# Token mix of a hybrid decoder layer: three branches and their merge as one stage instead of four

### Which function is being tuned?

```python
def ssm_branch(u, h0_re, h0_im, a_re, a_im, log_step, b_re, b_im, c_re, c_im, d_skip, w_glu, b_glu):
    ...
    ab_re, ab_im, bb_re, bb_im = ssm_discretise(a_re, a_im, log_step, b_re, b_im)
    bu_re = jnp.einsum('gnc,btgc->btgn', bb_re, uf)
    bu_im = jnp.einsum('gnc,btgc->btgn', bb_im, uf)
    ...
    p_re, p_im, h_re, h_im = lax.associative_scan(
        complex_affine_combine, (a_r, a_i, bu_re, bu_im), axis=1)
    ...
    y = (jnp.einsum('gcn,btgn->btgc', c_re.astype(f32), h_re)
         - jnp.einsum('gcn,btgn->btgc', c_im.astype(f32), h_im)
         + d_skip.astype(f32) * uf).reshape(nb, t, SSM_WIDTH)
    z = jax.nn.gelu(y)
    out = z * jax.nn.sigmoid(z @ w_glu.astype(f32) + b_glu.astype(f32))
    return out.astype(u.dtype), h_re[:, -1], h_im[:, -1]

def gmlp_branch(u, v, ln_g, ln_b, w_s, b_s):
    vn = layer_norm(v, ln_g, ln_b)
    ...
    s = (jnp.einsum('hts,bcshd->bcthd', w, vh)
         + jnp.transpose(b_s[:, :cl])[None, None, :, :, None])
    return u * s.reshape(nb, t, GMLP_WIDTH), vn

def pool_branch(xp, past, start_pos, w_pool, scale):
    ...
    d = (jnp.concatenate(means, axis=-1) - xf[:, POOL_PAST:]).reshape(
        nb, t, POOL_GROUPS, POOL_GROUP_CH)
    y = jnp.einsum('btgc,gcd->btgd', d, w_pool.astype(f32)).reshape(nb, t, POOL_WIDTH)
    y = y * scale.astype(f32)
    return y.astype(xp.dtype), xf[:, -POOL_PAST:].astype(xp.dtype)

def token_mix(x, st_re, st_im, st_pool, start_pos, p):
    proj = x @ p['w_in']
    ...
    y_a, h_re, h_im = ssm_branch(proj[..., :o1], ...)
    y_b, v_rows = gmlp_branch(jax.nn.gelu(proj[..., o1:o2]), jax.nn.gelu(proj[..., o2:o3]), ...)
    y_c, pool_buf = pool_branch(proj[..., o3:o4], st_pool, start_pos, p['pool_w'], p['pool_scale'])
    gates = jax.nn.sigmoid(proj[..., o4:].reshape(nb, t, N_BRANCH, D_MODEL) + p['b_gate'])
    merged = (gates[:, :, 0] * (y_a @ p['w_br_ssm'])
              + gates[:, :, 1] * (y_b @ p['w_br_gmlp'])
              + gates[:, :, 2] * (y_c @ p['w_br_pool']))
    return merged @ p['w_o'], h_re, h_im, v_rows, pool_buf
```

### Which lines change?

Scan, gating, pooling and merge become one stage (`mix`), in which each engine's program interleaves them. Ten of twenty pooling pieces (four groups by five column tiles) go between the projection of u and the scan, with the window sums on GpSimd; the other ten pieces and the 17 gating blocks go between the eight chains of the scan. The gating's inverse root and its affine part move to GpSimd (a power instead of ScalarE's square root). The full-precision u goes to memory and comes back when the scan is over. The sample columns of the scan, part of the second half's chains before, get matmuls of their own behind the chains. The first 20 merge steps (branches 1 and 2 of two output groups) run between the parts of skip, GELU and GLU; the weights of a merge group come as one contiguous block. The gate's product is stored in the order of the scan, and the merge reads it so. The first three up-projection weights are loaded in the `ffn` stage instead of the merge.

```diff
-    w_in = dram("w_in", [L, 128, KC, INC], "ExternalInput")
-    w_br = dram("w_br", [L, 128, 10, D], "ExternalInput")
+    w_in = dram("w_in", [L, 128, KC, O4], "ExternalInput")
+    w_m = dram("w_m", [L, KC, 128, 34, 128], "ExternalInput")
...
-    us = [nc.dram_tensor(f"us{i}", [8, 512, 144], BF16, kind="Internal").ap() for i in range(2)]
+    us = nc.dram_tensor("us", [8, 512, 272], BF16, kind="Internal").ap()
+    ufd = dram("ufd", [128, 4, 8, 272], "Internal")
...
+    def ssm_u_load_sp(l):
+        for n in (6, 7):
+            uf_out[n % 2].wait_ge(sp, (l, n))
+        gm_dve.wait_ge(sp, (l, "yb", NB - 1))
+        gm_pool.wait_ge(sp, (l, "vb", NB - 1))
+        po_mm.wait_ge(sp, (l, "y", 3, 4))
+        for g in range(2):
+            po_out[g].wait_ge(sp, (l, 3))
+        for cc in range(4):
+            sp.dma_start(out=z[:, cc], in_=ufd[:, cc]).then_inc(
+                z_in.h, z_in.tick((l, "z") if cc == 3 else None, 16))
...
+    def ssm_y_back(l, n):
+        for g2 in range(2):
+            ys_out[g2].wait_ge(sp, (l, n))
+        if n == 0:
+            ssm_mm.wait_ge(sp, (l, "ys"))
+        if n >= 2:
+            ssm_scan.wait_ge(sp, (l, "z", n - 2))
+        for gi in range(8):
+            sp.dma_start(out=ysb[n % 2][16 * gi:16 * gi + 16],
+                         in_=ys[n, gi].rearrange("(t c) j -> c t j", c=16)).then_inc(
+                y_in[n % 2].h, y_in[n % 2].tick((l, n) if gi == 7 else None, 16))
...
+    def gmlp_proj_pe(l, b):
+        c0 = b * 128
+        if b == 0:
+            win_in["g"].wait_ge(pe, (l, "w"))
+            po_act.wait_ge(pe, (l, "x", 1, 4))
+            po_act.wait_ge(pe, (l, "y", 1, 4))
+        else:
+            gm_act.wait_ge(pe, (l, "vg", b - 1))
+        for cc in range(2):
             for k in range(KC):
+                i_ = pe.matmul(pg[:, cc * 128:(cc + 1) * 128], win_g[:, k, cc * 128:(cc + 1) * 128],
+                               xb[:, k, c0:c0 + 128], start=k == 0, stop=k == KC - 1)
+        for k in range(KC):
+            i_ = pe.matmul(pg[:, 256:512], xb[:, k, c0:c0 + 128], win_g[:, k, 256:512], start=k == 0,
+                           stop=k == KC - 1)
+        i_.then_inc(gm_mm.h, gm_mm.tick((l, "v", b)))
...
+    def gmlp_mix_pe(l, b):
+        wsel = 1 if b == NB - 1 else 0
+        if b == 0:
+            gm_dve.wait_ge(pe, (l, "wtm"))
+        gm_pool.wait_ge(pe, (l, "vb", b))
+        if b > 0:
+            gm_dve.wait_ge(pe, (l, "sb", b - 1))
+        for h in range(4):
+            i_ = pe.matmul(pss(b)[64 * (h % 2):64 * (h % 2) + 64, (h // 2) * 128:(h // 2) * 128 + 128],
+                           vbl[b % 3][:, h * 64:h * 64 + 64], wtm[:, wsel, h, :], start=True, stop=True)
+        i_.then_inc(gm_mm.h, gm_mm.tick((l, "s", b)))
...
+    def gmlp_stats_dve(l, b):
+        gm_act.wait_ge(dve, (l, "vg", b))
+        gm_step(dve.bn_stats(stt6, vgl[b % 3]), 0)
+        if b > 1:
+            gm_dve.wait_ge(dve, (l, "n", b - 2))
+            gm_pool.wait_ge(dve, (l, "rs", b - 2))
+        gm_step(dve.bn_aggr(mvl[b % 2], stt6), 0, (l, "mv", b))
...
+    def gmlp_norm_dve(l, b):
+        gm_pool.wait_ge(dve, (l, "rs", b))
+        if b > 1:
+            gm_pool.wait_ge(dve, (l, "vb", b - 2))
+        gm_step(dve.tensor_scalar(vnl[b % 2], vgl[b % 3], mvl[b % 2][:, 0:1], rsl[b % 2][:, 0:1], ALU.subtract,
+                                  ALU.mult), 0, (l, "n", b))
...
+    def gmlp_out_dve(l, b):
+        c0 = b * 128
+        bso = BC_BSS if b == NB - 1 else BC_BSP
+        bct_in.wait_ge(dve, (l, "bct"))
+        gm_mm.wait_ge(dve, (l, "s", b))
+        gm_step(dve.tensor_tensor(ts_, pss(b), bct[:, bso:bso + 256], ALU.add), 0, (l, "sb", b))
+        gm_act.wait_ge(dve, (l, "ug", b))
+        gm_step(dve.tensor_tensor(yb[:, :, c0:c0 + 128], ts_.rearrange("p (a b) -> p a b", a=2), ugl[b % 4], ALU.mult),
+                0, (l, "yb", b))
...
+    def gmlp_rs_pool(l, b):
+        gm_dve.wait_ge(pool, (l, "mv", b))
+        if b > 1:
+            gm_dve.wait_ge(pool, (l, "n", b - 2))
+        pool.tensor_scalar(rsl[b % 2], mvl[b % 2][:, 1:2], EPS, None, ALU.add).then_inc(
+            gm_pool.h, gm_pool.tick((l, "ve", b)))
+        const_ready.wait_ge(pool, "half")
+        gm_pool.on(pool, pool.tensor_tensor(rsl[b % 2], rsl[b % 2], half_t, ALU.pow), (l, "ve", b)).then_inc(
+            gm_pool.h, gm_pool.tick((l, "rs", b)))
...
+    def gmlp_affine_pool(l, b):
+        vn, vb = vnl[b % 2], vbl[b % 3]
+        bct_in.wait_ge(pool, (l, "bct"))
+        gm_dve.wait_ge(pool, (l, "n", b))
+        pool.tensor_tensor(vn, vn, bct[:, BC_LNG:BC_LNG + 256], ALU.mult).then_inc(
+            gm_pool.h, gm_pool.tick((l, "vg", b)))
+        gm_pool.wait_ge(pool, (l, "vg", b))
+        if b > 2:
+            gm_mm.wait_ge(pool, (l, "s", b - 3))
+        if b < NB - 1:
+            pool.tensor_tensor(vb, vn, bct[:, BC_LNB:BC_LNB + 256], ALU.add).then_inc(
+                gm_pool.h, gm_pool.tick((l, "vb", b)))
+        else:
+            pool.tensor_tensor(vn, vn, bct[:, BC_LNB:BC_LNB + 256], ALU.add).then_inc(
+                gm_pool.h, gm_pool.tick((l, "vn", b)))
+            gm_pool.wait_ge(pool, (l, "vn", b))
+            pool.tensor_copy(vb, vn).then_inc(gm_pool.h, gm_pool.tick((l, "vb", b)))
...
+    def pool_proj_pe(l, k):
+        g, ti = po_key(k)
+        c0, n = TILES[ti]
+        if k == 0:
+            win_in["p"].wait_ge(pe, (l, "w"))
+            ssm_evac.wait_ge(pe, (l, "ufs"))
+        prev = k - 2 if k < 10 else k - 1
+        if k >= 2:
+            po_act.wait_ge(pe, (l, "x", *po_key(prev)))
+        for kk in range(KC):
+            i_ = pe.matmul(po_bank(k)[:, 0:n], win_p[:, kk, g * 128:(g + 1) * 128], xb[:, kk, c0:c0 + n],
+                           start=kk == 0, stop=kk == KC - 1)
+        i_.then_inc(po_mm.h, po_mm.tick((l, "x", g, ti)))
...
+    def pool_map_pe(l, k):
+        g, ti = po_key(k)
+        n = TILES[ti][1]
+        if k == 0:
+            wpl_in.wait_ge(pe, (l, "w"))
+        prev = k - 2 if k < 10 else k - 1
+        if k >= 2:
+            po_act.wait_ge(pe, (l, "y", *po_key(prev)))
+        po_pool.wait_ge(pe, (l, "d", g, ti))
+        pe.matmul(po_ybank(k)[:, 0:n], wpl[:, g, :], dT[k % 2][:, 0:n], start=True, stop=True).then_inc(
+            po_mm.h, po_mm.tick((l, "y", g, ti)))
...
+    def pool_sums_pool(l, k):
+        g, ti = po_key(k)
+        c0, n = TILES[ti]
+        win = 2 ** (g + 1)
+        po_act.wait_ge(pool, (l, "x", g, ti))
+        if ti == 4:
+            past_in.wait_ge(pool, (l, g))
+            cur, W = xps, 24
+            bufs = [a[:, 0:384].rearrange("p (s t) -> p s t", t=24) for a in (sa, sb_)]
+        else:
+            cur, W = xpp[:, c0:c0 + 528], 528
+            bufs = [sa, sb_]
+        x = cur
+        for kk in range(g + 1):
+            sh, lo = 2 ** kk, 2 ** (kk + 1) - 1
+            nxt = bufs[kk % 2]
+            po_step(pool.tensor_tensor(nxt[..., lo:W], cur[..., lo:W], cur[..., lo - sh:W - sh], ALU.add))
+            cur = nxt
+        if k >= 2:
+            po_mm.wait_ge(pool, (l, "y", *po_key(k - 2)))
+        d = dT[k % 2][:, 0:n]
+        if ti == 4:
+            d = d.rearrange("p (s t) -> p s t", t=8)
+        other = bufs[(g + 1) % 2]
+        po_step(pool.tensor_scalar(other[..., 16:W], cur[..., 16:W], 1.0 / win, None, ALU.mult))
+        po_step(pool.tensor_tensor(d, other[..., 16:W], x[..., 16:W], ALU.subtract), None if ti == 0 else (l, "d", g, ti))
+        if ti == 0:
+            rc_in.wait_ge(pool, "rc")
+            po_step(pool.tensor_tensor(d16, cur[:, 16:32], rc[:, g, :], ALU.mult))
+            po_step(pool.tensor_tensor(d[:, 0:16], d16, x[:, 16:32], ALU.subtract), (l, "d", g, ti))
...
+    EARLY = 20
+    M_STEPS = ([(dc, ti, i) for dc in (0, 1) for ti in range(5) for i in (1, 2)]
+               + [(dc, ti, 0) for dc in (0, 1) for ti in range(5)]
+               + [(dc, ti, i) for dc in range(2, KC) for ti in range(5) for i in range(3)])
+    M_LAST = {dc: max(s for s, x in enumerate(M_STEPS) if x[0] == dc) for dc in range(KC)}
...
+    def merge_step_pe(l, s):
+        dc, ti, i = M_STEPS[s]
+        c0, n = TILES[ti]
+        w = wm[dc % 2]
+        wm_in[dc % 2].wait_ge(pe, (l, dc))
+        before = m_before(s)
+        if before is not None:
+            me_sig.wait_ge(pe, (l, before))
+            me_dve.wait_ge(pe, (l, "m", before))
+        elif s < EARLY:
+            if s == 0:
+                for k in (18, 19):
+                    po_act.wait_ge(pe, (l, "y", *po_key(k)))
+                gm_dve.wait_ge(pe, (l, "yb", NB - 1))
+        else:
+            ssm_evac.wait_ge(pe, (l, "sg", 19))
+        b0, b1 = m_pair(s)
+        pgt, pbt = bank(b0)[:, 0:n], bank(b1)[:, 0:n]
+        for k in range(KC):
+            i_ = pe.matmul(pgt, w[:, 3 * k + i, :], xb[:, k, c0:c0 + n], start=k == 0, stop=k == KC - 1)
+        i_.then_inc(me_mm.h, me_mm.tick((l, "g", s)))
+        if i == 0:
+            ssm_scan.wait_ge(pe, (l, "ya", 19))
```

(220 more changed lines are left out.)

971 lines of the change are left out of this document (384 added, 587 removed).

### What does the profiler show before the change?

The page is one execution under the profiler, slowest core; times in us unless marked ns, Lnnn a source line. Parts: engine busy times, 40 slices in busy tenths (PEclk is TensorE's granted clock), DMA queues, the critical chain, the costliest instruction groups (busy, mean ns, idle before and its releaser), DMA issues.

```text
span 3129.8 us, 34175 instructions; the slowest of 8 cores (3094.2 to 3129.8 us)
## 1 busy us (share of the span) xinstructions
PE 2134.0 (68%) x11816; PEld 1069.3 (34%) x11816; DVE 1819.1 (58%) x2740; ACT 1214.8 (39%) x1646; POOL 223.8 (7%) x242
## 2 busy tenths in 40 slices
PE   4343547997549877886853445489975587878876
PEld 1112413443224334443421133144432233444433
DVE  7684534443557735775479754444426577367745
ACT  2233512322446624654252334222314566245523
POOL 1001000100110000000100010001011000000001
PEclk9556568999879988998975566789988799889988
DMA  8436032344334313331153251224253343043202
GB/s 126 66 73 81 1 40 37 31 43 81 115 124 86 62 41 95 60 53 36 34 125 65 67 71 17 25 35 43 30 128 108 113 70 62 28 112 57 48 28 78
DMA packets 261193, 203.03 MB, mean 65 GB/s; under 512 B 157344, under 2 KB 217504, under 8 KB 259744
## 3 DMA queue, kind: packets, MB, share of 16 engines
q0 software_dynamic: 96272, 91.76, 20.2%
q1 hardware_dynamic: 164752, 109.08, 12.9%
HBM read 238.95 MB, written 52.42 MB: 93 GB/s over the span
## 4 chain that ended last, share of the span: by engine, by line
PE 43%; DVE 24%; issue 11%; ACT 11%; DMA 9%; SPq 1%; DVEq 1%; POOL 0%; ACTq 0%; POOLq 0%
PE psa L1409 12%; PE psa L1126 11%; PE psa L1438 9%; PE psa L1130 5%; DVE arena L1534 4%; DVE arena L683 3%; ACT arena L1295 3%; ACT arena L1468 2%; DMA arena<-w_in 2%; DMA arena<-res 2%; DVE arena L1544 2%; DMA arena<-xT 2%; ACT arena L1478 2%; DVE arena L313 2%; DMA arena<-poolpast 2%
## 5 line engine op out<-in xcount | busy, mean ns | idle before, releaser
L1409 PE MATMUL psa<-arena 128*128 128x512 bf16 (+1 forms) x3520 | 671.1, 351 | 138.7 <-ACT arena L1468 136.3
L1534 DVE SCALAR_TENSOR_TENSOR arena<-arena 128x1184 f32<-128x1184 f32 (+1 forms) x352 | 465.6, 1365 | 209.3 <-ACT arena L1478 209.3
L1409 PEld LDWEIGHTS psa<-arena 128*128 128x128 bf16 x3520 | 315.7, 99 | 492.5 <-issue 175.4
L1438 PE MATMUL psa<-arena 128*128 128x512 bf16 (+2 forms) x2112 | 348.8, 328 | 79.0 <-DVE arena L1544 79.0
L1126 PE MATMUL psa<-arena 128*128 128x512 bf16 (+1 forms) x1920 | 394.9, 349 | 4.2 <-SPq L199 4.2
L1478 ACT ACTIVATE arena<-arena 128x1184 f32<-128x1184 f32 (+1 forms) x176 | 229.6, 1307 | 298.0 <-DVE arena L1523 162.8
L1220 DVE SCALAR_TENSOR_TENSOR arena<-arena,psa 128x512 f32<-128x512 f32 (+2 forms) x176 | 96.0, 556 | 400.6 <-PE psa L1438 217.6
L1283 ACT ACTIVATE arena<-arena 128x512 bf16<-128x512 f32 (+2 forms) x176 | 91.9, 531 | 547.6 <-DVE arena L1220 544.6
L1156 DVE TENSOR_TENSOR arena<-psa,arena 128x512 f32<-128x512 f32 (+1 forms) x240 | 146.7, 611 | 266.0 <-ACT arena L1141 142.3
L1141 ACT ACTIVATE arena<-psa,arena 128x512 f32<-128x512 f32 (+1 forms) x240 | 149.6, 623 | 346.4 <-PE psa L1126 332.6
L1438 PEld LDWEIGHTS psa<-arena 128*128 128x128 bf16 x2112 | 186.5, 102 | 237.0 <-issue 92.5
(11 more groups left out here) (143 smaller groups left out, 2321.2 us busy)
## 6 DMA issues: line engine op xcount, KB each, us to landing
arena<-w_up POOLq DMA_DIRECT2D x88, 512.0 KB, 5.1
res<-arena SPq DMA_DIRECT2D x44, 512.0 KB, 3.0
arena<-res SPq DMA_DIRECT2D x40, 512.0 KB, 5.8
arena<-w_in POOLq DMA_DIRECT2D x16, 768.0 KB, 10.0
arena<-xT SPq DMA_DIRECT2D x16, 512.0 KB, 6.1
arena<-w_in POOLq DMA_DIRECT2D x6, 1024.0 KB, 16.7
arena<-w_dn POOLq DMA_DIRECT2D x4, 1536.0 KB, 22.1
yT<-arena SPq DMA_DIRECT2D x12, 512.0 KB, 2.9
```

The source lines that it names most:

```text
L1409: i_ = pe.matmul(out, wup[ui % 3][:, k, j, :], xb[:, k, c0:c0 + n], start=k == 0, stop=k == KC - 1)
L1438: i_ = pe.matmul(out, wdn[:, k, dc * 128:(dc + 1) * 128], rhs[:, k], start=k == 0, stop=k == NPAIR - 1)
L1534: step(dve.scalar_tensor_tensor(o, h[:, j, t:W + t], s_[:, c_:c_ + 1], o, ALU.mult, ALU.add), 1 if t == 2 else None)
```

### How long did it take before?

| quantity | value |
|---|---|
| time, median of 3 runs | 3139.37 us (3138.84 to 3140.62) |
| the profiled execution's own time | 3131.01 us |
| its span | 3129.8 us (cores 3094.2 to 3129.8 us) |
| granted TensorE clock over the span | 0.837 of full speed |
| TensorE busy | 2134.0 us (68%) |
| VectorE busy | 1819.1 us (58%) |
| ScalarE busy | 1214.8 us (39%) |
| GpSimd busy | 223.8 us (7%) |
| DMA | 203.03 MB, mean 65 GB/s |

### What did the forecast say?

Outside the TensorE-bound merge, latency between engines was taken to bound the token mix. Per layer 100 + 152 + 100 + 213 = 565 us instead of 708, 286 saved in two, about 5 per layer given back: 2860 us, range 2770 to 2965.

### Faster or slower?

The kernel now needs 2.7% less time.

The changed kernel takes 3049.83 us (median of 4 runs), the kernel before 3139.11 us beside it: a ratio of 0.9726, 95% interval 0.9694 to 0.9757. That is 89 us less.

What follows compares the result with a forecast made beforehand.

Steps and rivals of the forecast that it cites:

- A scan turn of 19 us, 152 in all: Eight scan turns, each with two gating blocks and one pooling piece: TensorE some 15 us, GpSimd 12, with hand-offs 19 each.
- A front of 100 us: Before the scan: ten pooling projections, whose maps wait for GpSimd's sums, delay its start to about 100 us instead of 76.
- A tail of 100 us: Behind the scan: u's return with merge weights, 70 to 103 us, partly hidden by twenty merge steps; 100 us including the GLU.
- the merge is bound by TensorE: In the merge: TensorE busy 253.81 of 256 us before; the other 100 of 120 steps take 213 us.
- the GLU's product became cheap: Behind the scan: the strided gate, 5.16 us each before, becomes contiguous.
- the time given back in the FFN stage: In the FFN stage: up-projection weights now loaded only there collide with residual loads, giving back about 5 us per layer.
- The feared case: In the scan turns: in-order waits between GpSimd, ScalarE and TensorE stretch each to 38 us, about 3165 us; slower 0.05.

### Why was the prediction right and wrong?

The prediction said faster, 2860 us with a range of 2770 to 2965; the kernel took 3049.83, against 3139.11 before. The direction held, the size did not: 89 us instead of 280.

Three stretches of the new stage are named below. The front runs from the first projection to the first scan chain, the turns from there to the samples' y behind the eighth chain, and the tail from there to the last GLU matmul, with the first 20 merge steps in it.

**The main cause of the outcome.** The kernel became faster because 231 us per layer of gating (134) and pooling (97), bound by waits, ceased to be stages of their own, and by far less than forecast because most of them came back in what was left. In the second layer the token mix fell by 52 us, from 704.5 to 652.2, so some 179 us came back: 53 in the front (126.6 us against 73), and 163 in turns and tail (178.5 + 129.2 us, against 145 of the scan stage), less the 37 us by which the rest of the merge is shorter (218 against 255). The largest single cost among what came back is the window sums on GpSimd: with them left out, the kernel took 79 us less and the eight turns 147.7 us instead of 178.5. The second is the way of the full-precision u through memory: left out, 56 us less. Both together, with a later store of the samples' y, took 133 us away.

Two parts of the gain had no term of their own in the forecast. The program's first matmul starts 19 us earlier, since u's weights are now loaded ahead of x; how much of that reaches the end is not shown, for the front of the first layer is 20 us longer than that of the second (146.9 against 126.6 us). And the GLU's products, strided before, kept VectorE busy for 39.0 us of a layer and now for 12.0. How much of the 52 us comes from them and how much from the overlap is not shown: no kernel had the overlap without the contiguous gate.

**A scan turn of 19 us, 152 in all: wrong, and the step that failed was to let GpSimd run beside VectorE for nothing.** The turn was sized by TensorE (15 us forecast, 117.32 / 8 = 14.7 measured) and GpSimd (12 us forecast, 104.85 / 8 = 13.1 measured), both rightly. VectorE, the busiest engine of the turn, was left out of the sum: 128.90 / 8 = 16.1 us. Beside GpSimd its operations grow: in the mean over the turns its products of two on-chip operands take 784 ns instead of 680 and its scans 568 instead of 427. And TensorE waits in order for the sums, 19.7 us in the layer's turns. A turn took 178.5 / 8 = 22.3 us. Without the sums it took 147.7 / 8 = 18.5 us, 16 of the 31 us from VectorE's busy time and 15 from waits. That this is the turn that was forecast is partly luck, since GpSimd then did half of its work (49.22 us).

The Trainium skill, in "SBUF — State Buffer", section "SBUF: two separate sides", states that VectorE and GpSimd share one pair of memory ports under "an exclusive lock, not a bandwidth split", for VectorE operations with two inputs in that memory (against a GpSimd operation that reads it) or in a two-port mode. The traces agree: in the first chain, alone in the changed kernel and beside GpSimd's sums when the preparation was put ahead of the pooling, eight scans took 2.62 and 5.69 us and seven products of two on-chip operands 3.23 and 7.30, while four products with one operand in PSUM took 2.48 us both times.

**A front of 100 us: wrong by 27.** The forecast had the ten pooling pieces delay the scan by 24 us. It left out that u's full-precision stores, 4.4 MB a layer, share the buffers and the queue with u's own way: ScalarE waited 17.8 us for them and 15.1 more before its first pooling copy. And the preparation stands in program order behind maps that wait 25.1 us for GpSimd. These two costs add up: without the stores the front fell to 116.5 us, without the sums to 119.5, without both to 108.6. With the preparation put ahead of the pooling the first chain started 28 us earlier, but the second only 8.

**A tail of 100 us: wrong by 29.** The forecast priced the tail by the bytes of u's load and the merge weights, and put the loads of y at nothing. Without u's load the tail is still 117.1 us. VectorE is busy for 40.0 of the 129.2 us and waits 39.7 for y and the samples' y, whose 96 loads one queue issues one behind the other, 22.0 for the first merge step, whose weights land late, and 23.7 for later merge steps. How much of the tail each of these waits is worth was not shown. With the store of the samples' y moved behind the first loads the tail fell by 7 us, and the loads took the wait. What the tail would be without its late weights, or with the loads on two queues, was not tried.

**Right:** the merge is bound by TensorE (100 steps forecast at 213 us, 217.9 measured at clock 1.00), and the GLU's product became cheap (690 ns for 512 elements per partition where 1024 took 5164 in the mean).

**Right in direction, too small:** the time given back in the FFN stage, forecast at 5 us per layer. From the output projection to the next layer's first projection it is 854 us now and 847 before, and from there to the end of the program 840 and 830. Whether the moved weight loads are the reason was not tested.

**The feared case,** turns stretched to 38 us by in-order waits, did not come. The in-order round between engines is there: with the gating projection put ahead of the mix the kernel took 28 us less, but the turns fell by only 6 us of 178.5.

### What carries over to other kernels?

When idle stages are folded into one, the price is not the sum of busy times. For each engine that gains work, ask which others slow down beside it, and size the turn with their slower operations; the busiest engine belongs in that sum. Count the buffers that the overlap takes away: a tile that no longer fits on the chip comes back as stores in front, loads behind, and waits in both places. And an engine's program is a queue: what stands in it behind a wait for the slowest helper is delayed too, however ready it is.

### What did the runs show of the hardware?

- GpSimd and VectorE slow each other, in both directions. VectorE's scan of 128 elements went from 427 to 568 ns in the mean and back to 430 without the sums, its 512-element product from 680 to 784 and back to 683. Beside GpSimd through a whole chain, eight scans took 5.69 us instead of 2.62, while products with an operand in PSUM kept their 2.48 us for four. GpSimd's 16-element operations took 2.41 and 2.52 us beside VectorE's operations on 2304 elements (2.56 us for one), 0.22 us without.
- On GpSimd the scaling of 512 elements by a constant was slower than the addition of two operands of 527 elements: 1.63 and 1.06 us in the mean over the turns, 1.49 and 1.06 us in the front while VectorE stood idle.
- Two stores of 128 KB in rows of 64 bytes held the queue for 21.35 us on one core and 3.42 us on another, at the same place of the program in the same execution, and for 1.3 to 21.8 us over eight cores and two layers. What a transfer costs its queue depended on what was under way more than on the transfer.
